# Two product groups side by side at the entry of a stage, the last low half ahead of its square, and tile waits at the first product only

## What was changed

A new helper, `paired_products`, computes two groups together: for each tile k it does high and low features against the high weights of the first group, the high features against its low weights, and the two passes with high weights of the second group; the 8 passes with the low weights of the second group come last. It is used for the first two groups of each projection, of each of the three branches of each merge, and of the MLP. In the merge the first round of a branch leaves the loop, and both parts of the gated features are awaited before its pair. In the MLP the sums for the norm come after tile 4 of the pair. In the second block the last low half of the features is made before its square, for `up2` and `ple2`, and the sum of squares on TensorE comes one product later. Waits for feature tiles stand only at the first product that needs them; the loop over `down2` is unrolled for that.

```diff
@@ -490,6 +490,49 @@
         mm.then_inc(core.weights_used.sem, 1)
 
 
+def paired_products(core, pe, run, q, use, f, high, low, ready, width=T, cuts=None, between=None):
+    n = [split_count(run, 0, q + g) for g in range(2)]
+    outs = [bank(core, 2 * (f + g), 1024) for g in range(2)]
+    cuts = cuts or [(a, b, a) for a, b in parts(width)]
+    weights = [[w[:, split_slot(run, q + g), :].rearrange("p (k c) -> p k c", c=P) for w in (core.ring_high, core.ring_low)]
+               for g in range(2)]
+
+    def with_high(g, k):
+        for a, b, at in cuts:
+            to = outs[g][:, at:at + b - a]
+            pe.matmul(to, weights[g][0][:, k, :], high(k, a, b), start=(k == 0), stop=False, skip_group_check=True)
+            pe.matmul(to, weights[g][0][:, k, :], low(k, a, b), start=False, stop=False, skip_group_check=True)
+
+    def with_low(g, k):
+        for a, b, at in cuts:
+            mm = pe.matmul(outs[g][:, at:at + b - a], weights[g][1][:, k, :], high(k, a, b), start=False, stop=(k == KT - 1),
+                           skip_group_check=True)
+        return mm
+
+    pe.wait_ge(core.high_ready.sem, n[0])
+    pe.wait_ge(core.tile_free[f].sem, core.tile_free[f].at(use + 1))
+    for k in range(KT):
+        ready(k)
+        with_high(0, k)
+        if k == 0:
+            pe.wait_ge(core.split_ready.sem, n[0])
+        mm = with_low(0, k)
+        if k == KT - 1:
+            mm.then_inc(core.weights_used.sem, 1)
+        if k == 0:
+            pe.wait_ge(core.high_ready.sem, n[1])
+            pe.wait_ge(core.tile_free[f + 1].sem, core.tile_free[f + 1].at(use + 1))
+        with_high(1, k)
+        if between is not None and k in between:
+            between[k]()
+    pe.wait_ge(core.split_ready.sem, n[1])
+    for k in range(KT):
+        mm = with_low(1, k)
+    mm.then_inc(core.weights_used.sem, 1)
+
+
 def plain_product(core, pe, run, i, q, use, f, rhs, kts, width):
 
     slot = landed(core, pe, run, i, q)
@@ -933,8 +976,10 @@
         high, low = core.u.operands()
         ready = lambda k: core.u.wait(pe, k)
         for n, (name, g) in enumerate(order):
-            product(core, pe, *group(name, g), n // 2, n % 2, high, low, width=tokens(name, g),
-                    m=QH if name == "small" else P, ready=ready if n == 0 else None)
+            if n == 0:
+                paired_products(core, pe, runs["conv"], 0, 0, 0, high, low, ready, width=wx)
+            elif n > 1:
+                product(core, pe, *group(name, g), n // 2, n % 2, high, low, width=tokens(name, g), m=QH if name == "small" else P)
             if (name, g) == ("cq", 4):
                 pe.wait_ge(squared.sem, squared.at(4))
                 spread_sums(core, pe, lambda j: gemm(core, 2), [(j, squares[:, j, 0:wx]) for j in range(4)], lambda j: True,
@@ -2214,14 +2259,21 @@
         for b, run in enumerate(runs):
             if b == 1:
                 norm.turn(pe, 4)
-            with pe.Fori(0, 4) as i:
+            if b == 1:
                 for f in range(2):
-                    if b == 1:
-                        pe.wait_ge(h_gated.sem, h_gated.at(3 + f))
-                    product(core, pe, run, i, f, 4 * b + i, f, high, low, width=w, ready=ready if b == 0 else None)
+                    pe.wait_ge(h_gated.sem, h_gated.at(3 + f))
+
+            def branch_ready(k):
+                pe.wait_ge(split_made.sem, split_made.at(4 * b + k + 1))
+
+            paired_products(core, pe, run, 0, 4 * b, 0, high, low, ready, width=w)
+            for f in range(2):
+                product(core, pe, run, 0, 2 + f, 4 * b, 2 + f, y_high, y_low, kts=4, width=w, ready=None if f else branch_ready)
+            with pe.Fori(1, 4) as i:
                 for f in range(2):
-                    product(core, pe, run, i, 2 + f, 4 * b + i, 2 + f, y_high, y_low, kts=4, width=w,
-                            ready=lambda k: pe.wait_ge(split_made.sem, split_made.at(4 * b + k + 1)))
+                    product(core, pe, run, i, f, 4 * b + i, f, high, low, width=w)
+                for f in range(2):
+                    product(core, pe, run, i, 2 + f, 4 * b + i, 2 + f, y_high, y_low, kts=4, width=w)
 
     @block.scalar
     def _(act):
@@ -2355,6 +2407,7 @@
 
 
 SEAM = 64
+SUMS_AFTER = 4
 
 
 def out_mlp_stage(core, l):
@@ -2413,7 +2466,7 @@
         high, low = split.operands()
         for g in range(KT):
             product(core, pe, run_out, g // 4, g % 4, g // 2, g % 2, high, low, width=w, late=0 if g else 2,
-                    ready=lambda k: pe.wait_ge(merged_split.sem, merged_split.at(k + 1)))
+                    ready=None if g else lambda k: pe.wait_ge(merged_split.sem, merged_split.at(k + 1)))
             if g == 1:
                 pe.wait_ge(free[0].sem, evictions(0))
                 for a, b in parts(w):
@@ -2435,13 +2488,15 @@
         high, low = u.operands()
         pe.wait_ge(s["gains_split"].sem, s["gains_split"].at(2))
         for i in range(quarters):
-            for q in range(KT):
-                product(core, pe, run, i, q, use(i, q), q % 2, high, low, cuts=cuts, between=sums if i == q == 0 else None,
-                        ready=lambda k: pe.wait_ge(s["u_split"].sem, s["u_split"].at(k + 1)))
+            if i == 0:
+                paired_products(core, pe, run, 0, use(0, 0), 0, high, low, lambda k: pe.wait_ge(s["u_split"].sem, s["u_split"].at(k + 1)),
+                                cuts=cuts, between={SUMS_AFTER: sums})
+            for q in range(0 if i else 2, KT):
+                product(core, pe, run, i, q, use(i, q), q % 2, high, low, cuts=cuts)
             for q in range(KT):
                 product(core, pe, run, i, KT + q, use(i, KT + q), q % 2, lambda k, a, b: hidden_high[:, k, a:b],
                         lambda k, a, b: hidden_low[:, k, a:b], width=w, late=0 if q else 2,
-                        ready=lambda k: pe.wait_ge(s["hidden_ready"].sem, s["hidden_ready"].at(8 * i + k + 1)))
+                        ready=None if q else lambda k: pe.wait_ge(s["hidden_ready"].sem, s["hidden_ready"].at(8 * i + k + 1)))
 
     @block.scalar
     def _(act):
@@ -3375,8 +3430,8 @@
             nc.vector.tensor_tensor(x(k), x(k), gemm(core, k % 2, TX), ALU.add).then_inc(free[k % 2].sem, 1)
 
             dve.wait_ge(free[k % 2].sem, free[k % 2].at(k // 2 + 2))
+            following.gain_low(dve, x(k), gain(k), k, TX)
             squares.add(x(k), k)
-            following.gain_low(dve, x(k), gain(k), k, TX)
     mix_split.passed(KT)
     following.gain_passed(KT)
     core.flag("square_step").passed(1 + 2 * KT)
@@ -3433,21 +3488,21 @@
         high, low = core.u.operands()
         for q in range(4):
             product(core, pe, run, 0, q, 0, q, high, low, width=TX, ready=(lambda k: split.wait(pe, k - KT)) if q == 0 else None,
-                    between=(lambda: scale.sum(pe)) if q == 0 else None)
+                    between=(lambda: scale.sum(pe)) if q == 1 else None)
         with pe.Fori(1, run.groups // 4) as i:
             for q in range(4):
                 product(core, pe, run, i, q, i, q, high, low, width=TX)
-        with pe.Fori(0, 2) as i:
+        for i in range(2):
             for q in range(12):
                 part = q % 3
 
-                def acted_ready(k, part=part):
+                def acted_ready(k):
                     pe.wait_ge(low_made.sem, low_made.at(3 + 8 * part + k))
 
                 product(core, pe, run_down, i, q, i * 2 + q // 6 + pairs, q // 3 % 2,
                         lambda k, a, b: acted_high[:, 8 * part + k, a:b],
                         lambda k, a, b: acted_low[:, 8 * part + k, a:b], kts=(8, 8, 6)[part], width=TX,
-                        first=(part == 0), last=(part == 2), ready=acted_ready if q < 3 else None)
+                        first=(part == 0), last=(part == 2), ready=acted_ready if i == 0 and q < 3 else None)
 
     @block.scalar
     def _(act):
@@ -3510,8 +3565,8 @@
             nc.vector.tensor_tensor(x(k), x(k), gemm(core, k % 2, TX), ALU.add).then_inc(free[k % 2].sem, 1)
 
             dve.wait_ge(free[k % 2].sem, free[k % 2].at(pairs + k // 2 + 2))
+            split.gain_low(dve, x(k), gain(k), k, TX)
             squares.add(x(k), k)
-            split.gain_low(dve, x(k), gain(k), k, TX)
     core.flag("square_step").passed(1 + 2 * KT)
     cleared.passed(1)
     scale.passed()
@@ -3572,7 +3627,9 @@
         high, low = split.operands()
         for i in range(rounds):
             for f in range(2):
-                product(core, pe, run, i, f, i, f, high, low, width=TX, between=sum_and_turn if i == f == 0 else None,
+                if i == 0 and f == 1:
+                    sum_and_turn()
+                product(core, pe, run, i, f, i, f, high, low, width=TX,
                         ready=(lambda k: split.wait(pe, k - KT)) if i == f == 0 else None)
             if i == 0:
                 pe.wait_ge(copied.sem, copied.at(2))
```

## The computation

```python
# first block, two layers; the first layer also updates ctx (768 tokens in all)
u = x * (1.0 + sc1) + sh1
z = u @ w_in + b_in                          # projection: conv, mLSTM, latent attention, gates
y = (sigmoid(g0) * (y_conv @ w_conv_out) + sigmoid(g1) * (y_ml @ w_mlstm_out)
     + sigmoid(g2) * (o_x @ w_mla_out)) @ w_out + b_out      # merge; g0..g2 are products of u
x = layer_norm(alpha * x + g1_ * y, ln1_g, ln1_b)
x = layer_norm(alpha * x + g2_ * (square(relu((x * (1 + sc2) + sh2) @ w1 + b1)) @ w2 + b2), ln2_g, ln2_b)
# second block, one layer
x = x + mix(rms_norm(x, norm1_g) @ w_in) @ w_out
x = x + (gelu(gt) * val) @ w_down            # gt, val = split(conv3(rms_norm(x, norm2_g) @ w_up))
x = x + (p @ w_pe) * sigmoid(rms_norm(x, norm3_g) @ w_pg)
return rms_norm(x, final_g)
```

## Baseline

| | before |
|---|---|
| median of 3 runs | 3470.92 us |
| profiled execution, span | 3469.3 us |
| PE busy | 3298.5 us (95%) |
| DVE busy | 1795.9 us (52%) |
| ACT busy | 1185.9 us (34%) |
| POOL busy | 1098.1 us (32%) |
| L470, u_high (1504 matmuls) | 559.2 us, idle before 40.9 us, of it 25.2 us for u_low L822 |
| L470, hidden_high (1536 matmuls) | 537.6 us, idle before 21.8 us, of it 16.4 us for hidden_low L822 |
| L470, mlp_u_high (1024 matmuls) | 287.7 us, idle before 10.6 us, of it 7.4 us for mlp_u_low L2552 |

### Its profile

One profiled execution on the slowest core, in us unless ns is written; L12 is line 12 of the kernel. 1 busy time (PEld: TensorE's weight loads), 2 busy tenths in 40 slices (PEclk: granted clock), 3 DMA queues, 4 the chain that ended last, 5 costly groups with the idle time before them and its releaser, 6 DMA issues. The chain is left out here.

```text
span 3469.3 us, 50368 instructions
## 1 busy us (share of the span) xinstructions
PE 3298.5 (95%) x19060; PEld 2669.0 (77%) x19060; DVE 1795.9 (52%) x2674; ACT 1185.9 (34%) x1774; POOL 1098.1 (32%) x547
## 2 busy tenths in 40 slices
PE   5999999899999999997999998999999979999998
PEld 4888567788888888885677576787888847688886
DVE  2859444513368243244787555127433466677634
ACT  2233334531244122123242344324322364422223
POOL 2423001332232322322342003443444324344442
PEclk8999999999999999998999998999999989999999
DMA  6222154022221222221222340332333321233332
GB/s 181 65 56 58 43 160 140 11 62 60 62 67 55 62 63 65 61 61 44 73 72 54 102 129 22 88 97 85 91 92 92 97 60 57 71 97 91 94 94 79
DMA packets 549132, 270.16 MB, mean 78 GB/s; under 512 B 55922, under 2 KB 547146, under 8 KB 548827
## 3 DMA queue, kind: packets, MB, share of 16 engines
q1 hardware_dynamic: 547330, 267.20, 27.2%
q10 hardware_dynamic: 889, 0.30, 0.0%
q0 software_dynamic: 736, 0.17, 0.0%
HBM read 265.50 MB, written 2.10 MB: 77 GB/s over the span
## 5 line engine op out<-in xcount | busy, mean ns | idle before, releaser
L374 POOL TENSOR_TENSOR weights_low<-weight_ring,weights_high 128x1024 fp32r<-128x1024 f32 (+1 forms) x408 | 978.0, 2398 | 1800.2 <-ACT weights_high L365 1799.8
L365 ACT ACTIVATE weights_high<-weight_ring 128x1024 fp32r<-128x1024 f32 (+1 forms) x408 | 410.2, 1006 | 1246.2 <-PE ps L475 1212.8
L470 PE MATMUL ps<-u_high,weights_high 128*128 128x512 f32 (+1 forms) x1504 | 559.2, 381 | 40.9 <-DVE u_low L822 25.2
L470 PE MATMUL ps<-hidden_high,weights_high 128*128 128x512 f32 (+1 forms) x1536 | 537.6, 361 | 21.8 <-DVE hidden_low L822 16.4
L471 PE MATMUL ps<-u_low,weights_high 128*128 128x512 f32 (+1 forms) x1504 | 547.8, 374 | 0.0
L471 PE MATMUL ps<-hidden_low,weights_high 128*128 128x512 f32 (+1 forms) x1536 | 531.3, 361 | 0.0
L470 PEld LDWEIGHTS ps<-u_high,weights_high 128*128 128x128 f32 (+1 forms) x1504 | 287.3, 191 | 111.4 <-issue 32.4
L470 PEld LDWEIGHTS ps<-hidden_high,weights_high 128*128 128x128 f32 x1536 | 292.4, 190 | 77.6 <-issue 14.5
L475 PE MATMUL ps<-u_high,weights_low 128*128 128x512 f32 (+1 forms) x1504 | 336.6, 371 | 1.9 <-POOL weights_low L374 1.9
L471 PEld LDWEIGHTS ps<-u_low,weights_high 128*128 128x128 f32 (+1 forms) x1504 | 287.5, 191 | 55.4 <-issue 3.4
L471 PEld LDWEIGHTS ps<-hidden_low,weights_high 128*128 128x128 f32 x1536 | 290.8, 189 | 46.2 <-issue 0.2
(11 more groups left out here) (510 smaller groups left out, 4462.6 us busy)
## 6 DMA issues: line engine op xcount, KB each, us to landing
weight_ring<-in_w_in SPq DMA_DIRECT2D x262, 256.0 KB, 3.2
weight_ring<-in_w SPq DMA_DIRECT2D x256, 256.0 KB, 3.1
weight_ring<-in_w_mod SPq DMA_DIRECT2D x192, 256.0 KB, 3.8
weight_ring<-in_w_up SPq DMA_DIRECT2D x88, 256.0 KB, 3.1
weight_ring<-in_w_out SPq DMA_DIRECT2D x48, 256.0 KB, 3.2
weight_ring<-in_w_down SPq DMA_DIRECT2D x32, 256.0 KB, 3.1
weight_ring<-in_w_mla_out SPq DMA_DIRECT2D x32, 128.0 KB, 2.3
weight_ring<-in_w_conv_out SPq DMA_DIRECT2D x32, 128.0 KB, 2.3
```

Source lines behind the costliest of these rows:

```text
L365: act.activation(core.ring_high[:, split_slot(run, q), 0:n], core.ring[:, slot, 0:n], ACT.Copy).then_inc(core.high_ready.sem, 1)
L374: core.nc.gpsimd.tensor_tensor(core.ring_low[:, split_slot(run, q), 0:n], core.ring[:, (run.first + q) % SLOTS, 0:n], high.bitcast(F32), A ...
L470: pe.matmul(to, w_high[:, k, 0:m], high(k, a, b), start=(first and k == ks[0]), stop=False, skip_group_check=True)
```

## On the chip

The kernel needs nearly the same time, 0.49% less.

The changed kernel takes 3453.61 us, the median of 4 runs (3452.62 to 3459.27), and the kernel before took 3470.64 us (4 runs, 3470.29 to 3474.7). That is 17.0 us less; the ratio is 0.9951, with a 95% interval of 0.9937 to 0.9965. The forecast was 3461 us. The profiled execution of the changed kernel is the slowest of its four runs (3459.27 us); its span is 12.2 us shorter than the span before. Executions of one kernel spread by some microseconds (the kernel before took 3465.60 to 3475.31 us in 25 runs beside the first four experiments), so the experiments compare medians.

A forecast was written before the change was run, and what follows sets the result against it. TensorE, busy 3298.5 of 3469.3 us, was taken to bound the kernel. Gains of 14.5 us, less 3 us for rounded weights and 1.5 us for gated features, gave net 10 us: 3461 us, range 3452 to 3468.

The forecast's parts named there:

- 3 us for both projections: First products of both projections: most waits between feature tiles go, first-tile waits stay; 3 us gained.
- 4 us plus 2 us of clock for the merges: Merges: 4 us gained from waits between tiles, and 2 us for the stretch with the clock at 0.72.
- the 2 us: Both MLP entries: last-tile wait of 7.4 us goes, third product waits for the layer norm; 2 us gained.
- a miss of 3.5 us: Second block: low half ahead of its square brings the 5.1 us wait down; 3.5 us gained.
- 3 us for rounded weights: Four later branches and one MLP: second product's high weights needed sooner; 0.4 to 0.9 us each, 3 us lost.
- 1.5 us for gated features: Merges: both halves of the gated features are awaited together; 1.5 us lost.
- my strongest counter-case: Later merge branches lose 2 to 3 us each, norm chains move later, whole gain eaten: 3480 us; chance of slower 0.04.
- the term for the entries: Projections and merges: fewer waits between tiles and less slow clock; 3 us, 4 us and 2 us gained.

The follow-up runs named there:

- the first four experiments: Pairs at four entries only, on the kernel before: 3455.05 us; changed kernel without those: 3473.64; kernel before with dummy passes: 3476.91; with second block alone: 3471.36.

## Looking back

### Why the prediction was right, and where it missed

**The direction was right, and so was the place of the larger part; the main cause is matrix work moved ahead of the last feature tile.** At the entries of both projections and of the first branch of both merges VectorE makes eight tiles, in the same time before and after. With two groups of outputs side by side (a pair) TensorE does up to five passes (one pass is one block of weights over all tokens) per tile meanwhile and not two. At the second projection 35 of 48 passes had been issued when the last low tile was made, for 14 before, and the third product started 5.6 us sooner after the entry's first matmul. The four entries together are 16.4 us shorter in the traces, and with the pairs put at these entries alone the kernel took 3455.05 us against 3471.66 us, 16.6 us of the 17.0 us that the whole change brings; with the whole change but for these four pairs it took 3473.64 us against 3471.66 us.

**The step that failed is the size of that term: I took it from the waits.** I counted 3 us for both projections, and 4 us plus 2 us of clock for the merges; measured were 9.0 us and 7.35 us. The waits of TensorE for the low features of these entries, beyond those for a first tile (there are two of each kind, and I had named only the longer of each), are 4.5 us (25.2 us before, 20.7 us after) and 3.6 us (16.4 and 12.8 us), 8.1 us in all, so that no reading of them gives 16.4 us. Between them TensorE was "busy" with matmuls at half clock: 7.80 of 10.40 us at the second projection for 14 passes, with the granted clock at 0.50. The same time held 35 passes after the change, and the list of waits shows only 2.6 us there. The right sum counts passes. The second group of this entry, 24 passes at full clock, took from 1657.00 to 1662.63 us in the trace before, 0.235 us each. 21 fewer behind the last tile are 4.9 us; the stretch behind it (9.96 us at a mean clock of 0.79) also held 2.1 us of lost clock; a new wait of 1.0 us for a bank goes off. That makes an estimate of 6.0 us, for 5.6 measured.

**The clock belongs to the mechanism, but a regained clock without useful passes gives little.** The half-clock time of the second projection's entry fell from 14.5 to 4.5 us. The Trainium skill, in "TensorE: Matmul & The Clock Gate", section "Part 1: The HAM clock gate", says that the default state is throttled and that activity releases the throttle; this trace agrees, with 0.50 over the 10.40 us with gaps, and a rise to full clock in the stretch without. But in the kernel before with 2 or 3 dummy passes per tile, whose results are not used, in the same gaps the clock came back just as early (0.77 against 0.79 over the stretch) and that entry gained only 1.1 us, or 1.8 us without the three dummies behind the last tile; the kernel took 3476.91 us against 3471.66 us. A clock regained while waiting for tiles is worth something only when useful passes are there to be run. Nor was the order enough by itself: after the change, passes at half clock start 0.427 us apart (ten of them from 1633.63 to 1637.47 us), so an estimate for all 48 passes at half clock is 20.5 us, no less than the 20.36 us before. With the half clock throughout the old order would need 10.4 us and 34 passes more, 24.9 us, by the same estimate: the two help each other. How much of the 16.4 us would remain if the clock had stayed low was not tried.

**The MLP: the wait moved, as I had said, and the 2 us can't be confirmed.** The 7.4 us of waiting for the last tile went and 7.6 us for the first read-out of a bank came, since the read-out needs the layer norm. In layer 1 the first eight groups of the MLP take as long as before (76.0 us for 75.9 us). With the pair in the two MLPs alone the kernel took 3469.21 us against 3471.32 us, with an interval that holds no change.

**The second block: a miss of 3.5 us.** Making the last low half ahead of its square did cut its wait, from 5.1 to 1.4 us. I had looked only at that wait. The sum of squares moved one product later in the same step, from 1.0 to 6.2 us behind the first pass of the last tile; ScalarE, in the order of its program, did its steps on the sum ahead of the next weights, and the third product stood 3.3 us for them. 1.4 us more went on a bank that VectorE read late. Ahead of that read VectorE waited 1.4 us for ScalarE's rounding, which it now does ahead of each square, and two of its steps took 2.3 and 2.9 us for 0.7 us elsewhere; the share of each was not separated. With the changes of the second block alone the kernel took 3471.36 us against 3471.66 us.

**The costs in the later branches were about right in size, not in place.** I counted 3 us for rounded weights at four later branches and one MLP, and 1.5 us for gated features (an input of the second branch). The trace of the kernel with the later pairs alone shows 1.3 us for gated features and 1.3 us for weights, 2.6 us together. The weights cost only at the third branches, 0.4 and 0.9 us, and 0.6 us of the latter are a wait for the low weights from GpSimd; by the medians that kernel was 3.7 us slower (3475.05 against 3471.32 us). The 2 to 3 us at each branch of my strongest counter-case did not come. At the second MLP the pair waited 2.9 us for its rounded weights, where I had taken 0.9 us at most, and behind that 4.1 us for the bank, so that TensorE was not what the stage waited for.

The total came out at the lower end of the range, because the term for the entries was too small by 7.4 us (9 us for 16.4 us). All the rest together I had put at 1 us of gain, and the measured 17.0 us leave 0.6 us for it. That this came so near is luck: it was 5.5 us of gains, of which the second block's 3.5 us did not come and the MLP's 2 us are not confirmed, less 4.5 us of costs.

### What to carry to other kernels

Where an engine is fed tile by tile, count the work that could be done before the last tile and is left behind it, in units at full clock; do not take the gain from the idle time, since a slow-clocked engine looks busy. Put groups side by side only where tiles still arrive: elsewhere the pair asks for its second weights earlier and has nothing to gain; here it took 3475.05 us against 3471.32 us. When a sum or a wait is moved on one engine, look at what stands behind its consumer in the order of the other engines.

### What the runs showed that I had not expected

- Filling TensorE's gaps with dummy passes brought the clock back and made the kernel slower: at the second merge, where eight low tiles take only 7.25 us, the entry, from its first matmul to the third product, grew from 15.36 to 19.16 us.
- One and the same addition of 128x512 on VectorE took 0.69 or 2.8 us in the second block, before and after the change. The long ones lie under GpSimd's subtraction for the weights. In the changed kernel:

```profile
2975.97 0.69 DVE L1263 TENSOR_TENSOR square_sum<-square_sum,mixers 128x512 f32<-128x512 f32 x1
...
2979.50 2.77 DVE L1263 TENSOR_TENSOR square_sum<-square_sum,mixers 128x512 f32<-128x512 f32 x1
```

```profile
2979.04 2.69 POOL L374 TENSOR_TENSOR weights_low<-weight_ring,weights_high 128x1024 fp32r<-128x1024 f32 x1 [3.66 <-ACT weights_high L365]
```

The Trainium skill, in "GPSIMD Engine Reference", section "Specifications", lists GpSimd's SBUF interfaces as shared with VectorE, with contention for instructions of two SBUF inputs; these rows fit that, for the addition reads two tiles and its end follows that of the subtraction at 2981.73 us. The kernel before has such additions too:

```profile
2996.18 2.78 DVE L1218 TENSOR_TENSOR square_sum<-square_sum,mixers 128x512 f32<-128x512 f32 x1
```

In the kernel before, 12 of the 24 additions to square_sum in the second block took 2.71 to 2.78 us, and 4 of 24 took 2.76 or 2.77 us after the change. The long step moved with the order: in the down projection the eight additions fell from 2.8 to 0.69 us, and the eight steps that make the low half, now ahead of them and under the subtraction, rose from 0.74 to 2.3 us.
